# Moving fillers, splits and a LoRA product in the RWKV part of a hybrid trunk

### What is the reference?

```python
def _rwkv7_scan(r, w, k, v, kk, a):
    def step(S, inp):
        r_t, w_t, k_t, v_t, kk_t, a_t = inp
        sa = jnp.einsum('bhvk,bhk->bhv', S, kk_t)
        S = (S * w_t[:, :, None, :]
             - jnp.einsum('bhv,bhk->bhvk', sa, kk_t * a_t)
             + jnp.einsum('bhv,bhk->bhvk', v_t, k_t))
        return S, jnp.einsum('bhvk,bhk->bhv', S, r_t)
...
z = (h @ w_in).astype(jnp.float32)
z_ret, z_rw = z[..., :RET_IN], z[..., RET_IN:]
...
decay = jnp.exp(-jnp.exp(-jax.nn.softplus(-(w0 + jnp.tanh(wl) @ w2)) - 0.5))
iclr = jax.nn.sigmoid(a0 + al @ a2)
...
y_rw = _head_norm(y_rw, RWKV_LN_EPS).reshape(B, T, RWKV_WIDTH) * lnx_w + lnx_b
bonus = (jnp.sum(rh * kh * r_k, axis=-1, keepdims=True) * vh).reshape(B, T, RWKV_WIDTH)
out_rw = (y_rw + bonus) * gate
```

### Which lines change?

On PE the two calls of `more` within the chain of states are taken out, in each duo, so that their four parts fall to the last call; four more parts of the first duo's projection run ahead of its start, and its counters start at `[4, 8]`, so that each `more` of the first duo is one unit further on. The first LoRA product is issued one unit later (j of 3, not 2), while its `tanh` on ACT stands ahead of the split of unit 5, and a shift stands ahead of the exponentials. On DVE `split(6)` moves from the third level of the inverse to the end of the second, `split(9)` ahead of the sums of the fifth level, and the three additions of `rho_mixed` behind the first `scaled`.

```diff
--- before.py
+++ after.py
@@ -1110,8 +1110,8 @@
                         dve_affine(dve, norm_own, p - 1)
                         dve_add_bonus(dve, norm_own, p - 1)
                         dve_gate(dve, p - 1)
+                    split(6)
                 if l == 3:
-                    split(6)
                     if front:
                         dve_front_decay(dve, front_own, q)
                     split(7)
@@ -1124,10 +1124,10 @@
                     if norm:
                         dve_result_lo(dve, p - 1)
                 if l == 5:
+                    split(9)
                     if front:
                         dve_front_sum(dve, q)
                     dve_bonus_lo(dve, p)
-                    split(9)
             dve.wait_ge(sem("bonus_done"), p + 1)
             dve.tensor_tensor(bon_t[:, :, :], of_duo(acc[0][:, :]), z_at(p, V_BLOCK), ALU.mult).then_inc(sem("bonus_ready"), 1)
 
@@ -1138,9 +1138,6 @@
             for g in range(DUO):
                 dve.tensor_scalar(state[:, 0, g, :], state_of(0, g), decay_end[:, NCHUNK * g:NCHUNK * g + 1], None, ALU.mult)\
                    .then_inc(sem("state_ready"), 1)
-            for i in (1, 2, 3):
-                last = dve.tensor_tensor(rho_mixed[:, i - 1, :, :], mixed_of(i, 0), rho_in[:, i // 2::2, i % 2, :], ALU.add)
-            last.then_inc(sem("rho_mixed"), 1)
             ends = decay_end[:, :].rearrange("p (g c o) -> p c g o", g=DUO, o=1)[:, 1:NCHUNK - 1, :, :]
             dve.wait_ge(sem("own_done"), 10 * p + 4)
             own(dve.tensor_tensor(own_states[:, :, :, :], acc[0][:, 0:T].rearrange("p (c g n) -> p c g n", c=2, g=DUO),
@@ -1150,6 +1147,10 @@
                 own(*(dve.scalar_tensor_tensor(scaled[:, g, :], state[:, c - 1, g, :],
                                                decay_end[:, NCHUNK * g + c:NCHUNK * g + c + 1], own_states[:, c - 1, g, :],
                                                ALU.mult, ALU.add) for g in range(DUO)))
+                if c == 1:
+                    for i in (1, 2, 3):
+                        last = dve.tensor_tensor(rho_mixed[:, i - 1, :, :], mixed_of(i, 0), rho_in[:, i // 2::2, i % 2, :], ALU.add)
+                    last.then_inc(sem("rho_mixed"), 1)
                 dve.wait_ge(sem("state_done"), 3 * p + c + 1)
                 for g in range(DUO):
                     dve.scalar_tensor_tensor(state[:, c, g, :], step_of(g), decay_end[:, NCHUNK * g + c:NCHUNK * g + c + 1],
@@ -1385,7 +1386,6 @@
             pe.wait_ge(sem("step_ready"), 2 * p + 2)
             pe.wait_ge(sem("state_ready"), 6 * p + 2)
             step_state(1).then_inc(sem("state_done"), 1)
-            more(pe, p, parts, 2)
             pe.wait_ge(sem("rho_mixed"), p + 1)
             out_state(1, 0).then_inc(sem("own_done"), 1)
             out_own(0, 1)
@@ -1434,18 +1433,19 @@
                     rwkv_prepare_act(eng)
                 if j == 2:
                     act_front_square(eng, 0)
+                if j == 4:
+                    act_front_tanh(eng, 0, acc[3], tp[0])
                 if j == 5:
-                    act_front_tanh(eng, 0, acc[3], tp[0])
+                    once(eng, "z_ready", 12)
+                    act_shift(eng, 0, (2,))
                 if j == 6:
                     act_front_exp(eng, 0)
-                    once(eng, "z_ready", 12)
-                    act_shift(eng, 0, (2,))
                 if j == 7:
                     split_hi(eng, RET_N, 0)
                     act_front_root(eng, 0)
                     split_hi(eng, RET_N, 1)
             elif role == "pe":
-                if j == 2:
+                if j == 3:
                     once(eng, "masks_landed", 16)
                     once(eng, "lora_inputs", 5)
                     eng.wait_ge(stg_written, 12)
@@ -1522,7 +1522,7 @@
             if role == "pe":
                 eng.wait_ge(sem("kk_sum_read"), 1)
                 eng.wait_ge(sem("tanh_ready"), 4)
-                more(eng, 0, parts, 4)
+                more(eng, 0, parts, 8)
             elif role == "dve":
                 dve_front_bonus(eng, 0)
                 dve_front_keys(eng, 0)
@@ -1556,7 +1556,7 @@
                     rwkv_act(eng, p, p > 0, p < LAST)
             elif role == "pe":
                 for p in range(DUOS):
-                    rwkv_pe(eng, p, p > 0, p < LAST, [0, 4] if p == 0 else [0, 0])
+                    rwkv_pe(eng, p, p > 0, p < LAST, [4, 8] if p == 0 else [0, 0])
 
 
 
```

### What does the profiler show before the change?

How to read it: one execution, slowest core, us unless ns; L and a number is a source line. 1 busy time by engine, 2 the same in 40 slices (tenths; PEclk the granted TensorE clock), 3 DMA queues, 4 the chain that set the end, 5 groups by cost and what they waited for, 6 DMA issues and landing times.

```text
span 2290.9 us, 34590 instructions
## 1 busy us (share of the span) xinstructions
PE 2271.3 (99%) x13654; PEld 1916.3 (84%) x13654; DVE 1433.6 (63%) x1491; ACT 1107.4 (48%) x1373; POOL 208.6 (9%) x155
## 2 busy tenths in 40 slices
PE   8999999999999999999999999999999999999998
PEld 7877787788888888888888888888888888888887
DVE  5476787665664664665575567765754754665664
ACT  6456555454443443443444547845443443443444
POOL 0001243400000000000010001100100100100001
PEclk9999999999999999999999999999999999999999
DMA  8653444446666666666666655566666666566655
GB/s 288 188 159 96 131 124 129 143 166 186 184 192 194 186 195 193 179 200 194 193 186 191 196 179 173 159 202 184 187 194 193 185 198 192 178 202 193 191 191 169
DMA packets 218650, 415.73 MB, mean 181 GB/s; under 512 B 13392, under 2 KB 21968, under 8 KB 218384
## 3 DMA queue, kind: packets, MB, share of 16 engines
q1 hardware_dynamic: 216944, 411.09, 59.4%
q0 software_dynamic: 1424, 2.49, 0.3%
q10 hardware_dynamic: 144, 0.14, 0.0%
HBM read 411.58 MB, written 2.10 MB: 181 GB/s over the span
## 4 chain that ended last, share of the span: by engine, by line
PE 94%; DVE 2%; ACT 2%; DMA 1%; issue 1%; SPq 0%; ACTq 0%; DVEq 0%
PE acc_pair L258 19%; PE acc_pair L260 18%; PE acc_pair L259 18%; PE acc_pair L275 10%; PE tp_pair L275 10%; PE tp_pair L281 5%; PE acc_pair L281 5%; PE tp_pair L903 3%; PE acc_pair L903 1%; PE tp_pair L425 1%; DVE w_lo L247 1%; DMA raw<-in_ev_w_in 1%; PE acc_pair L1939 1%; PE tp_pair L1939 1%; PE tp_pair L1305 0%
## 5 line engine op out<-in xcount | busy, mean ns | idle before, releaser
L247 DVE TENSOR_TENSOR w_lo<-raw,w_hi 128x1024 fp32r<-128x1024 f32 (+1 forms) x760 | 1004.3, 1328 | 725.9 <-ACT w_hi L242 720.2
L242 ACT ACTIVATE w_hi<-raw 128x1024 fp32r<-128x1024 f32 (+1 forms) x760 | 799.8, 1056 | 900.1 <-PE acc_pair L260 561.8
L275 PE MATMUL acc_pair<-xT_both,w_hi 128*128 128x512 f32 x1024 | 317.9, 392 | 0.0
L275 PE MATMUL tp_pair<-xT_both,w_hi 128*128 128x512 f32 x1024 | 316.2, 390 | 0.0
L258 PE MATMUL acc_pair<-w_hi,xT_both 128*128 128x512 f32 (+1 forms) x736 | 292.5, 397 | 0.9 <-DVE w_lo L247 0.7
L260 PE MATMUL acc_pair<-w_hi,xT_both 128*128 128x512 f32 (+1 forms) x736 | 284.6, 387 | 0.0
L259 PE MATMUL acc_pair<-w_lo,xT_both 128*128 128x512 f32 (+1 forms) x736 | 284.2, 386 | 0.0
L258 PE MATMUL acc_pair<-w_hi,hidA_hi 128*128 128x512 f32 x640 | 249.8, 390 | 0.3 <-DVE w_lo L247 0.3
L260 PE MATMUL acc_pair<-w_hi,hidA_lo 128*128 128x512 f32 x640 | 249.1, 389 | 0.0
L259 PE MATMUL acc_pair<-w_lo,hidA_hi 128*128 128x512 f32 x640 | 249.0, 389 | 0.0
L258 PE MATMUL acc_pair<-w_hi,hidB_hi 128*128 128x512 f32 x624 | 244.4, 392 | 0.0
(11 more groups left out here) (295 smaller groups left out, 2249.4 us busy)
## 6 DMA issues: line engine op xcount, KB each, us to landing
raw<-in_ff_w SPq DMA_DIRECT2D x512, 512.0 KB, 4.2
raw<-in_ev_w_in SPq DMA_DIRECT2D x112, 512.0 KB, 3.7
raw<-in_od_w_in SPq DMA_DIRECT2D x64, 512.0 KB, 4.3
raw<-in_ev_w_out SPq DMA_DIRECT2D x32, 512.0 KB, 4.0
raw<-in_od_w_out SPq DMA_DIRECT2D x32, 512.0 KB, 3.7
x<-in_x_in SPq DMA_DIRECT2D x8, 512.0 KB, 8.4
raw<-in_ev_w_in SPq DMA_DIRECT2D x8, 288.0 KB, 4.8
z<-in_x_turned SPq DMA_DIRECT2D x4, 512.0 KB, 5.6
```

The lines of the kernel that those rows point to most:

```text
L242: act.activation(w_hi[:, j % RING, :, 0:wide], raw[:, j % RING, :, 0:wide], ACT.Copy).then_inc(hi_ready, 1)
L247: dve.tensor_tensor(w_lo[:, j % RING, :, 0:wide], raw[:, j % RING, :, 0:wide], w_hi[:, j % RING, :, 0:wide], ALU.subtract).then_inc(lo_rea ...
L275: last = nc.tensor.matmul(o[:, :], w_hi[:, j % RING, kt % KU, c * P:(c + 1) * P], both, start=(kt == 0), stop=(kt == KT - 1))
```

### How long did it take before?

| what | value |
|---|---|
| median of three runs | 2292.65 us (2292.61 to 2292.78) |
| profiled execution, own time | 2292.78 us |
| its span in the trace | 2290.9 us |
| PE busy | 2271.3 us (99%) |
| DVE busy | 1433.6 us (63%) |
| ACT busy | 1107.4 us (48%) |
| PE share of the chain that ended last | 94% |
| PE busy in the stretch 160 to 183 us, first duo's start | 20.19 of 23.00 us |
| PE busy in the stretch 183 to 445 us, all that follows of the duos | 261.27 of 262.00 us |

### Did it help?

The edit cost 1.5% of the run time.

| | before | after |
|---|---|---|
| median | 2292.72 us (four runs) | 2327.67 us (four runs) |
| ratio | | 1.0152, 95% interval 1.0135 to 1.017 |
| span of the profiled execution | 2290.9 us | 2325.9 us |
| PE busy | 2271.3 us | 2283.9 us |
| PE idle (span less busy) | 19.6 us | 42.0 us |

The kernel became 34.95 us slower. The prediction had the side right, and the size was off: 2311 us, range 2302 to 2319 us. The two spans divide the 35.0 us into two parts: PE is idle for 22.4 us more, and PE is busy for 12.6 us longer with the same 13654 matmuls.

The account below looks back on a forecast made before the run. The prediction took PE, busy 99% of the span, to bound the kernel. Its added waits summed to about +20 us, taken as +18 us for overlap, giving 2311 us, between 2302 and 2319 us.

Parts of the forecast that it names:

- PE bounds the kernel, so each new wait lengthens it: Whole kernel: PE is busy 99% of the span and later stages leave no idle time to give back.
- The chain of states: Four duos: rho_mixed comes behind own_states and scaled, so the fillers' 1.4 us become idle in each; +5.6 us.
- The bonus sum of the fifth level: Split of unit 9 goes ahead; PE waits about 1.2 us in three duos, half in the last; +4 us.
- The first duo: Fillers one unit ahead of splits: unit 2 +3.4 us, 1 us back at rhs_tok; units 5-7, fourth level +5 us.
- The preparation: Later LoRA product delays DVE; four extra parts cover the 1.3 us seen wait, units 5-7 late; +3 us net.
- The matmuls themselves stay the same in number: Whole kernel, on PE: matmul count is unchanged, so the forecast sums only the waits.
- I take +18, since some of these waits will overlap: Whole kernel: the terms' sum of about +20 us is lowered to +18 us for overlapping waits.

### Why the prediction had the side right and the size wrong

The main cause of the slowdown is that PE, which bounds the kernel, was made to wait at places where its input is split or summed later than it is asked for: PE's idle time grew from 19.6 to 42.0 us. On top of it PE's clock was at 1.2 GHz, at these waits, for a total of about 37 us instead of 7 us, and the same matmuls took 12.6 us longer. 22.4 + 12.6 us are the measured 35.0 us.

- **PE bounds the kernel, so each new wait lengthens it: right.** The waits that are new in the changed kernel's trace add up to the growth of its idle time, 22.4 us, to within 0.2 us.
- **The chain of states, forecast at +5.6 us, by 1.4 us for each duo: right as a wait, too small as a cost.** In the chain of states PE waits 6.2 us in all for `rho_mixed`, whose additions on DVE the change moves back. With only the fillers (the two calls of `more` in the chain) out and these additions later, the kernel took 2304.58 instead of 2290.64 us, +13.9 us, since in three of four chains the clock fell at the wait. With only the fillers taken out it took 2291.51 us, no measurable difference: the fillers as such were worth nothing while `rho_mixed` came early, and the later `rho_mixed` made the cost.
- **The bonus sum of the fifth level, forecast at +4 us because the split of unit 9 goes ahead of it: right.** PE waits 4.1 us for it. With only the splits of units 6 and 9 moved the kernel took 7.3 us longer.
- **The earlier split of unit 6 had no term in the sum: missed.** It delays `w_inv` in the third level of the last two duos, 0.9 us each, 1.7 us in all.
- **The first duo, whose fillers run one unit ahead of the splits, forecast at +3.4 us for unit 2, -1 us back at `rhs_tok` and +5 us for units 5 to 7 and the fourth level: near in size, with one step wrong.** The waits were 3.31 us, -1.0 us, and 1.50 us (unit 5), 2.92 us (unit 7) and 0.8 us (fourth level), 5.2 us for the rest. Unit 6 did not stall; that the rest still came to 5 us is partly luck. With only the first duo's parts moved ahead unit 6 did wait, 1.36 us, and the kernel took 8.5 us longer.
- **The preparation, an estimate of +3 us: near, but not as described.** Two splits come late, by 1.54 and 0.75 us. The extra parts were to cover the wait of 1.3 us for `seen`; it stayed at 1.2 us, as the later LoRA product lengthens it: with that product alone moved it was 4.30 us, and the kernel took 7.0 us longer. Net it makes 2.2 us.
- **"The matmuls themselves stay the same in number", and so the sum is one of waits: this step failed.** Their number stayed at 13654 and their time did not: PE was busy for 12.6 us longer, with the granted clock at 0.50 for about 37 us instead of 7 us. No term stood for the clock, although the profile before showed the sign: a granted clock of 0.93 from 160 to 183 us, where it was at 0.50 for 3.4 us right behind waits of 1.3 and 0.5 us. With only the fillers out and `rho_mixed` later, a duo in whose chain the clock fell took 2.6 us more than one with the same wait of 1.5 us where it did not.
- **"I take +18, since some of these waits will overlap": wrong, by little.** They stand one behind the other on one engine. The sum of 20 us was nearer to the 22.4 us of idle time, which also holds the 1.7 us for `w_inv` that had no term.

The Trainium skill, "TensorE: Matmul & The Clock Gate", section "What's actually happening", says that PE's clock has two levels, 1.2 GHz after idleness and 2.4 GHz when busy. The trace agrees on the levels: a microsecond is at 0.50 or at 1.00, unless the clock changes within it. In the chains of states it fell at waits of 1.54 us with small matmuls around them. The Trainium skill, "TensorE: Matmul & The Clock Gate", section "Wait — 56ns, not 53.3ns?", puts back-to-back matmuls of 512 columns at 426.7 ns apart at the lower level; the trace has 0.43 us.

What stays open: why a wait of the same length drops the clock in one place and not in another. With only the fillers out and `rho_mixed` later, the second duo kept 1.00 and in the third the clock fell, both at a wait of 1.54 us; and at the start of the first duo, which that run leaves as it was, the waits of 1.3 and 0.5 us were there without the fall that the kernel before has. `rho_mixed` later with the fillers left in was not run, so that whether it costs anything by itself is not shown.

### What carries over to other kernels?

On a kernel that TensorE bounds, price a new wait twice: once as idle time, and once as the clock that it may drop for the matmuls behind it. Look in the profile before for a short wait that was already followed by a lower granted clock; its windows give a price to start from. A filler is free to go only if what it covers is ready by then, so move the filler and the producer that it hides one at a time.

### What did the runs show of the hardware?

I had not expected waits this short to drop the clock. With only the chain's fillers out and `rho_mixed` later, it fell in three of four duos at waits of 1.54 us for `rho_mixed`, in a run of 64-column matmuls, and stayed low for 6.8 us each time (in the whole change in four of four, for 3.4 to 6.8 us). With only the splits of units 6 and 9 moved, PE waited 0.66 to 1.26 us for the bonus sum and the chain behind kept its twelve large matmuls; there it fell in none of four. With the fillers out and `rho_mixed` in its old place, so the same chain of small matmuls with waits of at most 0.3 us, it fell in none of four either. A longer wait was no surer sign: at 3.31 us for unit 2 the clock fell in the whole change, and did not with only the first duo's parts moved ahead.
